# Sixteen weight conversions per attention head, moved from the projection to the score products

### Which function is being tuned?

```python
def diff_attention(q, k, v, lam):          # S 4096, 4 heads, 2 maps, dk 128, dv 256
    def block(args):
        i, qi = args
        s = jnp.einsum('bqhcd,bkhcd->bhcqk', qi, k).astype(jnp.float32) * scale
        s = jnp.where(kpos[None, :] <= qpos[:, None], s, neg)
        p = jax.nn.softmax(s, axis=-1)
        a = p[:, :, 0] - lam * p[:, :, 1]
        return jnp.einsum('bhqk,bkhe->bqhe', a.astype(v.dtype), v)
...
    def expert_block(args):                # 32 experts, float32 weights: 1024x512, 1024x512, 512x1024
        xb, e = args
        return jnp.dot(jax.nn.silu(jnp.dot(xb, w1[e])) * jnp.dot(xb, w3[e]), w2[e])
```

### Which lines change?

The eight conversions that were issued while a head is projected are now issued between its score products. All sixteen of a head wait for every eighth score product; which weights are converted in a head, and in which order, stays as it was. The other waits and DMAs of GpSimd stay in their order.

```diff
                     for g in range(NG):
-                        if h < 4:
-                            e.wait_ge(d_h[g % 2], 16 * ((h * NG + g) // 2 + 1))
-                            convert(e, d, t.d_wb, 32 + 16 * h + g)
                         if h >= 1:
                             store(h - 1, g)
                         c = mod_piece(h, g)
                         if c is not None:
                             load_ada(c + 2)
                     if h < 4:
-                        for k in range(8):
-
-                            e.wait_ge(s_sc, NP * h + 16 * k + 1)
-                            convert(e, d, t.d_wb, 40 + 16 * h + k)
+                        for k in range(16):
+
+                            e.wait_ge(s_sc, NP * h + 8 * k + 1)
+                            convert(e, d, t.d_wb, 32 + 16 * h + k)
```

### What does the profiler show before the change?

The page is one execution under the profiler, slowest core; times in us unless marked ns, Lnnn a source line. Parts: engine busy times, 40 slices in busy tenths (PEclk is TensorE's granted clock), DMA queues, the critical chain, the costliest instruction groups (busy, mean ns, idle before and its releaser), DMA issues. The chain is left out here.

```text
span 4220.7 us, 63637 instructions; the slowest of 8 cores (4164.1 to 4220.7 us)
## 1 busy us (share of the span) xinstructions
PE 3168.2 (75%) x20236; PEld 1900.8 (45%) x20236; DVE 1701.2 (40%) x3263; ACT 1458.4 (35%) x2717; POOL 1060.7 (25%) x1033
## 2 busy tenths in 40 slices
PE   2999965898799899898199995773777777778500
PEld 1556642576476576576044443442343333334200
DVE  2566743534543643643011114667222222222276
ACT  2445531475276376376011112331222222222211
POOL 2566540000000000000011111220332322233287
PEclk9789987999899999999599997886999999999855
DMA  8766658826723822721711214550999999993398
GB/s 188 133 138 133 131 112 145 135 41 100 153 41 63 170 44 48 154 41 41 149 62 64 75 50 141 170 177 25 304 296 285 293 288 263 273 300 116 130 299 273
DMA packets 241695, 637.91 MB, mean 151 GB/s; under 512 B 31840, under 2 KB 151776, under 8 KB 217952
## 3 DMA queue, kind: packets, MB, share of 16 engines
q0 software_dynamic: 97456, 377.02, 40.0%
q1 hardware_dynamic: 137872, 239.40, 18.3%
q10 hardware_dynamic: 6048, 17.43, 1.1%
HBM read 661.02 MB, written 242.22 MB: 214 GB/s over the span
## 5 line engine op out<-in xcount | busy, mean ns | idle before, releaser
L995 PE MATMUL pO<-dv,PT 128*128 128x257 bf16 x4224 | 558.7, 272 | 62.6 <-ACT PT L1100 25.3
L1100 ACT ACTIVATE PT<-pS 128x1024 bf16<-128x1024 f32 x480 | 486.0, 1022 | 155.4 <-PE pS L988 155.2
L995 PEld LDWEIGHTS pO<-dv,PT 128*128 128x128 bf16 x4224 | 378.2, 97 | 197.5 <-issue 139.0
L171 PE MATMUL pY<-W,actT 128*128 128x512 bf16 x1008 | 261.7, 406 | 200.8 <-ACT actT L1903 149.1
L171 PE MATMUL pS<-hTg,Wd 128*128 128x512 bf16 x1024 | 259.9, 406 | 117.3 <-DMA hTg<-hT_d 77.2
L988 PE MATMUL pS<-dqT,dkT 128*128 128x256 bf16 (+1 forms) x2176 | 318.1, 269 | 0.0
L171 PE MATMUL pA<-hg,Wr 128*128 128x512 bf16 x1024 | 267.5, 409 | 17.7 <-DVE hg L656 8.9
L171 PE MATMUL pG<-W,xT 128*128 128x512 bf16 x1008 | 246.3, 389 | 3.3 <-DMA W<-wb_eg,widx 3.3
L171 PE MATMUL pU<-W,xT 128*128 128x512 bf16 x1008 | 239.3, 380 | 0.0
L171 PEld LDWEIGHTS pY<-W,actT 128*128 128x128 bf16 x1008 | 94.1, 101 | 320.2 <-issue 240.7
L171 PE MATMUL pp<-hg,Wg 128*128 128x512 bf16 x1024 | 231.5, 379 | 0.0
(11 more groups left out here) (256 smaller groups left out, 5462.5 us busy)
## 6 DMA issues: line engine op xcount, KB each, us to landing
ypad_d<-yblk SPq DMA_DIRECT2D x126, 512.0 KB
xt<-x SPq DMA_DIRECT2D x64, 512.0 KB
wb_eg<-w_exp_gate POOLq DMA_DIRECT2D x32, 1024.0 KB, 11.0
hTg<-hT_d SPq DMA_DIRECT2D x32, 1024.0 KB
wb_eu<-w_exp_up POOLq DMA_DIRECT2D x32, 1024.0 KB, 12.4
wb_ed<-w_exp_down POOLq DMA_DIRECT2D x32, 1024.0 KB, 10.4
x_d<-x1t SPq DMA_DIRECT2D x32, 512.0 KB
x1t<-x_d SPq DMA_DIRECT2D x32, 512.0 KB
```

The lines of the kernel that those rows point to most:

```text
L171: ins = e.matmul(out, lhsT=lhs(k), rhs=rhs(k), start=(k == 0), stop=(k == n - 1))
L995: ins = e.matmul(pO[qb][c][:, 0:257], lhsT=pt[:, j, c * 256 + qb * 128:c * 256 + (qb + 1) * 128], rhs=dv[:, 2 * m + j, 0:257], start=(m == ...
L1100: e.activation(out=pt[:], in_=p[:], func=AF.Exp, scale=sc_scale).then_inc(s_ex, 2)
```

### How long did it take before?

| | |
|---|---|
| time of the kernel, median of 3 | 4227.28 us |
| the profiled execution | 4222.26 us |
| span of its slowest core, and of the fastest | 4220.7 us, 4164.1 us |
| TensorE busy, share of the span | 75% |
| ScalarE, VectorE, GpSimd busy | 35%, 40%, 25% |
| packets of the GpSimd queue, share of 16 DMA engines | 40.0% |
| packets of SyncE's queue, share of 16 DMA engines | 18.3% |
| attention stage on core 0, first to last projection or score product | about 650 to 1985 us |

### What was expected?

TensorE was taken to bound the attention stage. Of its waits 76.4 - 12 - 8 = about 56 us go, plus some 6 us of slower matmuls; discounted for other cores, 52 us off 4227 gives 4175 us, range 4145 to 4212 us.

### Did it help?

Change in run time: -2.4%.

The changed kernel takes 4125.21 us (median of 4; the kernel before 4229.58 us beside it), a ratio of 0.9764 with a 95% interval of 0.9739 to 0.9788. The forecast was 4175 us, at lowest 4145 us. In some executions, of every kernel here, a die had a lower clock and took longer; each of the two medians counts one of them, while the ratios and all readings of traces leave such dies out.

A forecast was written before the change was run, and what follows sets the result against it.

The forecast's parts named there:

- the wait for the first weights: Attention stage: the 46.5 us wait for the first weights stays, since those were issued ahead of every conversion.
- The wait that was to stay: Head projections: of 76.4 us waiting for `hTg`, about half of the 23.19 us wait and 5 to 10 us of others stay.
- The slower matmuls: Behind long `hTg` waits, sixteen matmuls take 6.54 us instead of 3.83; three or four fewer such places give some 6 us.
- The discount for other cores: Whole kernel: shared memory may dilute the gain and the slowest core may gain less, so 52 us is taken off 4227.

### Why was the prediction wrong?

**The main cause of the gain** is that 2 MB conversions no longer compete with the loads of `hTg` while a head is projected. TensorE's waits for `hTg` went from a median of 76.8 us per core to 0, and the projection's matmuls behind them from 259.9 to 238.3 us of busy time on the slowest cores; the two make 98 us of the 99.5 us by which the time from the first to the last use of `hTg` got shorter (1126.3 to 1026.8 us). With the same waits and issues of GpSimd in the projection, but only 8 of 128 rows converted there, the kernel kept the gain (4123.21 us, 1027.5 us for that stretch, no waits on six of eight cores); with eight full conversions put back in head 0's projection alone, 39.3 us of waits came back, and the ratio to the kernel before was 0.9926, against 0.9809 without them on the same chip.

**What was right.** That the projection is where TensorE waits, by 76.4 us; that a conversion costs about 6 us of all sixteen DMA engines (eight in 100 us took 52, or 6.5 each); that the score products, with twice the conversions, would see a DMA share of about 0.5 and not slow down (0.52 to 0.54 measured, TensorE 94% busy before and after); that the wait for the first weights stays (40.1 and 42.2 us on the slowest cores before and after).

**The wait that was to stay: 20 us forecast, 0 to 4.4 us measured.** The forecast kept half of the longest wait, 23.19 us at the start of head 0, since other loads stood there too, and 8 us of the others. It looked at who else was in flight, and didn't add up what a group of 512 tokens needs. The trace had the numbers for an estimate (queue, packets, MB, share of sixteen engines, core 0 from 700 to 800 us):

```profile
q0 software_dynamic: 2441, 8.46, 57.5%
q1 hardware_dynamic: 6589, 7.00, 30.9%
```

In these 100 us of head 0's projection SyncE's queue (the second row) moved 7.00 MB in 30.9% of the sixteen engines' time, so about 4.6 us for the 1024 KB of a group; a conversion takes about 6 us; half a modulation piece (512 KB), at the 6.8 us per MB of GpSimd's queue (8.46 MB in 57.5%), 3.6 us. That is 14 us of work for the DMA engines in a group that TensorE does in some 12 us when it needn't wait (the changed kernel issues two loads of `hTg` every 24.3 us there): the backlog grows. Without the conversion it is 8 us, and the loads catch up within a group; the changed kernel's trace agrees, with the engines 66% busy from 680 to 730 us on core 1, 8 us of each 12. With four of the eight conversions left in each projection it is 11 us, and the waits were 12.1 us, not half of 76. So the loads at the start of the stage, which the forecast took for a cause of their own, made waits only on top of conversions. The waits fade near the step's time and don't stop at one point: in head 2, without modulation pieces, seven groups took 75% of the engines' time in 100 us, about 10.7 us each, and core 0 still waited 11.0 us there (3.7 in head 3).

**The slower matmuls: 6 us forecast, 21.6 us measured.** The forecast expected three or four fewer long waits with slower matmuls behind them. In the order of time of the kernel before, core 0 has ten waits from 2.5 to 23 us, and behind nine of them fifteen or sixteen matmuls take 5.0 to 6.5 us instead of 3.4 to 3.6, some 1.3 to 2.9 us lost each, 20 us in all; a wait of 3.65 us cost as much as one of 23:

```profile
1105.71 6.17 PE L171 MATMUL pS<-hTg,Wd 128*128 128x512 bf16 x16 [3.65 <-DMA hTg<-hT_d]
...
1440.78 3.40 PE L171 MATMUL pS<-hTg,Wd 128*128 128x512 bf16 x15 [2.86 <-DMA hTg<-hT_d]
```

In the 2.3 us after the wait of 3.65 us the granted clock was 0.50, the level of 1.2 GHz; behind the wait of 2.86 us it was 1.00, the level of 2.4 GHz. So the term should have gone by the number of waits more than by their length: with eight conversions back in head 0 alone, 39.3 us in about four waits brought some 5 us of slower matmuls (244.1 us busy against 239.3 on the same chip), and with four left in each projection 12.1 us in about three waits brought as much (244.0). That idle time does it without the conversions' traffic was shown by loading `hTg` late in the changed kernel: with no conversion in flight 41.2 us of waits brought 12 us of slower matmuls. There it took some 26 waits, most of them below 2 us, so a short one costs less on average, and that the traffic adds nothing isn't shown. The Trainium skill (TensorE: Matmul & The Clock Gate, Part 1: The HAM clock gate) says that the clock is gated by how busy the engine has lately been, between 1.2 and 2.4 GHz; these rows agree in kind, with a granted clock of 0.50 and matmuls of up to 635 ns behind a wait, beside 1.00 and the usual 379.

**The discount for other cores: 10 us forecast, none measured.** All eight cores lost their waits alike (71.0 to 88.5 us before, 0 to 4.4 after), and the median span of a core fell by 97 us (4203.4 to 4106.3), as the slowest's did (4220.7 to 4123.1). The three steps together, 20, 15 and 10 us, make up most of the 50 us between the 4175 us that were forecast and the 4125.21 measured.

**What stays open.** Whether `hTg` was held back in the core's own sixteen DMA engines or in the memory that all eight cores load at the same moment isn't settled: every core runs the same program, and no kernel here set one against the other. The sums above go by the time that packets took, and such a time may hold waiting for either. The length of the conversions' packets (32 KB in the trace, against 1 KB of `hTg`) isn't the main cause: in 1 KB packets on all sixteen engines the kernel took 0.9983 (0.9963 to 1.0003) of the time before, with 58.7 us of waits. But it isn't cleared of a part, since the cut conversions also took more of the engines' time for each MB (7.9 us against 6.7), and the kernel before has no trace on that chip.

### What carries over to other kernels?

Before a transfer with slack is put beside a stage, add up the DMA engines' time that one step of the stage needs, load by load, and compare it with the step's time on the engine that bounds it. Here 14 us in a step of 12 made 76.8 us of waits, 11 us made 12.1, and 8 us made none, so a removal that took the sum well below the step's time gave back all the waits and not a share. Put background copies where the DMA share is low; here they cost nothing between the score products at 0.52. And count TensorE's waits one by one: on core 0 nine of ten from 2.5 to 23 us were followed by matmuls at a lower clock that lost 1.3 to 2.9 us.

### What did the runs show of the hardware?

- The fall is sharp: 76.8 us of waits on one chip with eight conversions in each projection, 12.1 us with four on another, and a median of 0 with none on both.
- The modulation weights, on GpSimd's queue like the conversions, landed in 11.0 us instead of 21.2 us once no conversion stood around them. The Trainium skill (DMA: Bandwidth & Descriptors, Issuing engines are not separate DMA queues) says that transfers of the scalar, sync and gpsimd engines end up on the same sixteen DMA engines and interleave. The trace agrees: SyncE's loads of `hTg` came late beside GpSimd's conversions, for a median of 76.8 us of waits, and 0 us without them.
- A wait of 1.22 us was followed by slow matmuls (5.30 us for sixteen) and one of 2.55 us was not (3.61 us): the length of a single wait alone doesn't tell.
- The kernel before differed by about 20 us between chips (medians of 4208, 4209 and 4227 us), the changed one hardly (4124 to 4126 us, and 4112.57 to 4130.36 us on another chip for the kernel that converts 8 of 128 rows in the projection).
